# A decoder layer on eight cores: other engines and another order for copies, squares, scalings and loads

### What is the reference?

```python
h = rms_norm(x, g1); z = h @ w_in
lru_x, lru_gate, conf_a, conf_b = split(z, 4)          # 512 columns each
lru_x = causal_dwconv(lru_x, lru_conv_w, b)            # 4 taps: the short convolution
y_lru = rg_lru(lru_x, ...) * gelu(lru_gate)            # gates r, i: block products of lru_x
c = causal_dwconv(conf_a * sigmoid(conf_b), 31 taps)
c = silu(layer_norm(c))
x = x + concat(y_lru, c) @ w_out
q = rms_norm(x, g2) @ w_q; k, v = split(rms_norm(mem, gm) @ w_kv)
x = x + softmax(q k^T / 16) v @ w_o                    # 4 heads, 256 memory rows
g, u = split(rms_norm(x, g3) @ w_up)
x = x + (gelu(causal_dwconv(g, 3 taps)) * u) @ w_down
y = rms_norm(x, gf)
```

### What was edited?

- Short convolution: the copies of groups 2 and 3 go from VectorE to ScalarE, behind the exponential of groups 0 and 1 of the same tile. The copy of group 0 of the next tile stands ahead of zx of group 2.
- The squares of a later x tile and the scalings of w_in stand in other places of VectorE's program, mostly in the next tile.
- ScalarE squares the decay ahead of the norm's ln and exp, from tile 3 on.
- w_in's remaining columns are loaded in tiles 3 to 5, the v half of w_kv in tiles 6 and 7. The reload of x (on SyncE's queue) waits until w_out has landed.
- Half of the query products of blocks 3 and 4 are put between the transposes and the products with v of the block before.
- Last norm: GpSimd scales by gf ahead of the norm factor; ScalarE takes 6 of these scalings, VectorE 8 slices in place of 12, GpSimd multiplies three slices of the last block.

```diff
 def pe_G(h, t, j):
-    h.wait_ge(s_lxb, g + 1)
+    if j < 2:
+        h.wait_ge(s_lxb, 2 * t + j + 1)
+    else:
+        h.wait_ge(s_lxa, 2 * t + j - 1)
...
 def act_lru(h):
                     h.activation(out=ab[p][:, j, 0:W], in_=trb[g % 2][:, 0:W], func=AF.Exp, ...)
+                    if j < 2:
+                        h.wait_ge(s_c, g + 3)
+                        h.wait_ge(s_i, g + 1)
+                        h.activation(out=lxb[g % 2][:, 0:W], in_=PS[3 + (g + 2) % 3][:, 0:W],
+                                     func=AF.Copy).then_inc(s_lxa, 1)
...
+                if t < 3:
+                    for n in RS_AT(t):
+                        act_rs(h, n)
+                h.wait_ge(s_a, 4 * t + 4)
+                if t > 0:
+                    h.wait_ge(s_u, 4 * t)
+                h.activation(out=omb[:, :, 0:W], in_=ab[p][:, :, 0:W], func=AF.Square).then_inc(s_a2, 1)
+                if t >= 3:
+                    for n in RS_AT(t):
+                        act_rs(h, n)
...
 def dve_lru(h):          # tiles ahead of the core's own; n = t + 1
+                nx = NX(t)
                 dve_st(h, t, 0)
-                dve_lx(h, t, 2)
...
-                dve_lx(h, t, 3)
                 dve_st(h, t, 1)
...
+                else:
+                    for i in (range(4) if t - 1 == 2 else (2, 3)):
+                        dve_xsq(h, NX(t - 1), i)
+                if n == OWN0:
+                    dve_hT(h, OWN0)
+                if 7 <= t - 1 <= 10:
+                    dve_wg(h, 2 * t - 15)
                 dve_scan(h, t - 1, 0)
...
                 dve_st(h, t, 3)
+                elif n < OWN0:
+                    dve_xsq(h, nx, 0)
+                    dve_xsq(h, nx, 1)
...
                 dve_scan(h, t - 1, 3)
...
+                dve_lx(h, n, 0)
+                dve_zx(h, n, 2)
                 if 7 <= t <= 10:
-                    for k in (2 * t - 14, 2 * t - 13):
-                        h.tensor_scalar(out=WIN[:, k, 512:2048], ...)
-                dve_zx(h, n, 2)
-                if n < OWN0:
-                    dve_xsq(h, nx, 0)
-                dve_lx(h, n, 0)
-                if n < OWN0:
-                    dve_xsq(h, nx, 1)
+                    dve_wg(h, 2 * t - 14)
                 dve_zx(h, n, 3)
-                if n < OWN0:
-                    dve_xsq(h, nx, 2)
-                    dve_xsq(h, nx, 3)
                 dve_lx(h, n, 1)
...
 def pe_att(h):
             for u in range(5):
                 pe_T(h, u, 1)
+                if u in (2, 3):
+                    pe_q(h, u + 1, (4,))
                 pe_PV(h, u, 0)
...
                 pe_o(h, u, range(4, 8))
                 if u < 3:
-                    pe_q(h, u + 2, range(8))
+                    pe_q(h, u + 2, range(8) if u == 0 else range(4))
...
 def act_ffn(h):
             act_gelu(h, 119)
+            act_pre(h, 13, range(3))
             act_rsn(h, 13, DB["n", 13])
             act_sq(h, 14)
             act_rsn(h, 14, DB["n", 14])
+            act_pre(h, 14, range(5, 8))
...
 def dve_ffn(h):
-            dve_hn(h, 13, range(4, 8))
-            dve_hn(h, 14)
+            dve_hn(h, 13, range(5, 8))
+            dve_hn(h, 14, range(5))
...
 def pool_prog(h):
             for n in range(10, 13):
-                pool_fin(h, n, range(8))
-            pool_fin(h, 13, range(4))
+                pool_gf(h, n, range(8))
+                pool_rs(h, n, range(8))
+            pool_gf(h, 13, (3, 4))
+            pool_rs(h, 13, range(5))
+            pool_rs(h, 14, range(5, 8))
...
 def sp_prog(h):
             h.wait_ge(s_mixL, 20)
+            h.wait_ge(d_wout, 128)
```

More of the change, by code:

```diff
@@ L155, in build_nc @@
             sem(n) for n in ("s_xsq", "s_sx", "s_lnx", "s_rsb", "s_hT", "s_wgA", "s_wgD"))
-        s_z, s_zx, s_zh, s_c, s_lxb, s_r, s_i, s_th, s_ti, s_a, s_a2, s_sqh, s_sq, s_st, s_u, s_scan, s_hst = (
-            sem(n) for n in ("s_z", "s_zx", "s_zh", "s_c", "s_lxb", "s_r", "s_i", "s_th", "s_ti", "s_a", "s_a2", "s_sqh",
+        s_lxa, s_z, s_zx, s_zh, s_c, s_lxb, s_r, s_i, s_th, s_ti, s_a, s_a2, s_sqh, s_sq, s_st, s_u, s_scan, s_hst = (
+            sem(n) for n in ("s_lxa", "s_z", "s_zx", "s_zh", "s_c", "s_lxb", "s_r", "s_i", "s_th", "s_ti", "s_a", "s_a2", "s_sqh",
                              "s_sq", "s_st", "s_u", "s_scan", "s_hst"))
@@ L172, in build_nc @@
                              "s_oT", "s_o", "s_ax"))
-        s_fg, s_fg1, s_fin, s_aff, s_tap, s_ge, s_fu, s_hid, s_fd, s_fx = (
-            sem(n) for n in ("s_fg", "s_fg1", "s_fin", "s_aff", "s_tap", "s_ge", "s_fu", "s_hid", "s_fd", "s_fx"))
+        s_fg, s_fg1, s_pre, s_fin, s_aff, s_tap, s_ge, s_fu, s_hid, s_fd, s_fx = (
+            sem(n) for n in ("s_fg", "s_fg1", "s_pre", "s_fin", "s_aff", "s_tap", "s_ge", "s_fu", "s_hid", "s_fd", "s_fx"))
         d_fu = [sem("d_fu%d" % i) for i in range(6)]
@@ L296, in pe_gate @@
             if q == 0:
-                h.wait_ge(d_win1, 64)
+                h.wait_ge(d_win1, 96)
                 h.wait_ge(s_wgD, 12)
@@ L459, in act_lru @@
                                      func=AF.Copy).then_inc(s_kvA, 1)
-                for n in RS_AT(t):
-                    act_rs(h, n)
+                if t < 3:
[8 more added lines that the diff above has]
+                        act_rs(h, n)
                 if t == 3:
@@ L467, in act_lru @@
                     h.activation(out=rsm[:, :], in_=rsm[:, :], func=AF.Exp, scale=-0.5).then_inc(s_rsm, 1)
[L468 to L471, removed]
                 h.wait_ge(s_a2, t + 1)
@@ L578, in dve_kv, with dve_wg @@
                 h.tensor_copy(out=vv[:, mc, nh * 512:(nh + 1) * 512], in_=RB("kv", e)[:, :]).then_inc(s_kvD, 1)
+        NX = lambda t: t + 2 if t < 2 else t + 3
+        def dve_wg(h, k):
+            h.wait_ge(d_win1, 96)
+            h.tensor_scalar(out=WIN[:, k, 512:2048], in0=WIN[:, k, 512:2048], scalar1=P("g1", k), scalar2=None,
+                            op0=ALU.mult).then_inc(s_wgD, 1)
         def dve_lru(h):
@@ L640, in dve_lru @@
                 dve_st(h, t, 3)
+                if t == 2:
+                    for i in range(4):
+                        dve_xsq(h, 4, i)
+                elif n < OWN0:
+                    dve_xsq(h, nx, 0)
+                    dve_xsq(h, nx, 1)
                 if t <= 2:
-                    if t == 2:
-                        for i in range(4):
-                            dve_xsq(h, 4, i)
                     dve_zx(h, n, 0)
@@ L656, in dve_lru @@
                                                op0=ALU.mult, op1=ALU.mult).then_inc(s_mT, 1)
+                dve_lx(h, n, 0)
+                dve_zx(h, n, 2)
                 if 7 <= t <= 10:
-                    h.wait_ge(d_win1, 64)
-                    for k in (2 * t - 14, 2 * t - 13):
-                        h.tensor_scalar(out=WIN[:, k, 512:2048], in0=WIN[:, k, 512:2048], scalar1=P("g1", k), scalar2=None,
-                                        op0=ALU.mult).then_inc(s_wgD, 1)
-                nx = t + 2 if t < 2 else t + 3
-                dve_zx(h, n, 2)
-                if n < OWN0:
-                    dve_xsq(h, nx, 0)
-                dve_lx(h, n, 0)
-                if n < OWN0:
-                    dve_xsq(h, nx, 1)
+                    dve_wg(h, 2 * t - 14)
                 dve_zx(h, n, 3)
-                if n < OWN0:
-                    dve_xsq(h, nx, 2)
-                    dve_xsq(h, nx, 3)
                 dve_lx(h, n, 1)
@@ L675, in dve_lru @@
                     dve_kv(h, KV(t, 1))
-                if n + 1 == OWN0:
-                    dve_hT(h, OWN0)
                 if n == OWN0:
@@ L722, in pool_lru @@
                     load_k(h, WK, 0, t - 1, d_wk)
[L723 to L728, removed]
+                if t in (3, 4, 5):
+                    load_w(h, WIN, w_in, 512 * t - 1024, 512 * t - 1024, 512, d_win1)
+                if t in (6, 7):
+                    load_k(h, WV, 1024, t - 6, d_wv)
                 if t == NT - 1:
@@ L1020, in pe_att @@
                 pe_T(h, u, 1)
+                if u in (2, 3):
+                    pe_q(h, u + 1, (4,))
                 pe_PV(h, u, 0)
                 pe_T(h, u, 2)
+                if u in (2, 3):
+                    pe_q(h, u + 1, (5,))
                 pe_PV(h, u, 1)
                 pe_T(h, u, 3)
+                if u in (2, 3):
+                    pe_q(h, u + 1, (6,))
                 pe_PV(h, u, 2)
+                if u in (2, 3):
+                    pe_q(h, u + 1, (7,))
                 pe_PV(h, u, 3)
@@ L1088, in act_att @@
                     act_oT(h, u, hh)
+                    if u in (2, 3) and hh in (0, 2):
+                        evac_q(h, u + 1, (5 + hh,))
                 act_rsn(h, (2, 4, 6, 7, 8)[u], 7)
@@ L1095, in act_att @@
                 if u < 3:
-                    evac_q(h, u + 2, (1, 3, 5, 7))
+                    evac_q(h, u + 2, (1, 3, 5, 7) if u == 0 else (1, 3))
                 act_sq(h, 5 + u)
@@ L1144, in dve_att @@
                 late = u in (2, 3)
```

(63 more changed lines are left out.)

### What does the profiler show before the change?

The page is one execution under the profiler, slowest core; times in us unless marked ns, Lnnn a source line. Parts: engine busy times, 40 slices in busy tenths (PEclk is TensorE's granted clock), DMA queues, the critical chain, the costliest instruction groups (busy, mean ns, idle before and its releaser), DMA issues.

```text
span 1398.9 us, 21776 instructions; the slowest of 8 cores (1387.4 to 1398.9 us)
## 1 busy us (share of the span) xinstructions
PE 1245.7 (89%) x6760; PEld 649.7 (46%) x6760; DVE 886.6 (63%) x1548; ACT 650.4 (46%) x1087; POOL 270.7 (19%) x337
## 2 busy tenths in 40 slices
PE   4778797879999989999988978999999999999992
PEld 1223242334444445555545544455555555555551
DVE  5686888776667612444477576666666666666665
ACT  1768796666654733433444464222222222222562
POOL 3223244123135400000110010001010010100296
PEclk9899999899999999999999999999999999999997
DMA  9746584111200093007000064005022050500024
GB/s 134 103 62 105 77 120 54 25 25 24 27 1 1 3 199 101 1 1 121 1 1 1 1 103 79 1 0 91 1 41 50 1 91 1 83 9 1 17 93 132
DMA packets 55503, 69.46 MB, mean 50 GB/s; under 512 B 1888, under 2 KB 47072, under 8 KB 55392
## 3 DMA queue, kind: packets, MB, share of 16 engines
q0 software_dynamic: 44608, 51.12, 24.4%
q1 hardware_dynamic: 10784, 16.95, 4.2%
HBM read 110.80 MB, written 8.39 MB: 85 GB/s over the span
## 4 chain that ended last, share of the span: by engine, by line
PE 70%; DVE 11%; issue 6%; POOL 5%; ACT 4%; DMA 2%; DVEq 0%; POOLq 0%; ACTq 0%
PE ps L181 67%; POOL RX L1362 3%; DMA WS<-w_out 2%; POOL RX L1365 2%; DVE RX L492 1%; DVE mx L1103 1%; PE ps L287 1%; DVE RX L507 1%; PE ps L291 1%; DVE XTB L1178 1%; DVE TMP L527 1%; DVE XTB L536 1%; ACT WS L450 1%; ACT RX L427 1%; DVE TMP L550 1%
## 5 line engine op out<-in xcount | busy, mean ns | idle before, releaser
L181 PE MATMUL ps<-WS 128*128 128x410 bf16 (+1 forms) x1398 | 257.2, 340 | 8.9 <-DVE XTB L1045 5.3
L181 PE MATMUL ps<-WS,XTB 128*128 128x410 bf16 x1270 | 243.3, 338 | 11.0 <-DVE RX L1332 5.4
L181 PE MATMUL ps<-XTB,WS 128*128 128x416 bf16 (+2 forms) x1024 | 219.3, 367 | 0.1
L1285 ACT ACTIVATE KVR<-ps,pvs 128x410 f32<-128x410 f32 x120 | 83.0, 692 | 289.0 <-PE ps L181 289.0
L181 PE MATMUL ps<-MIXR,WS 128*128 128x410 bf16 (+2 forms) x992 | 188.1, 336 | 5.3 <-DMA WS<-w_out 4.8
L181 PEld LDWEIGHTS ps<-WS 128*128 128x128 bf16 x1398 | 136.5, 98 | 120.5 <-issue 15.5
L181 PEld LDWEIGHTS ps<-WS,XTB 128*128 128x128 bf16 x1270 | 122.9, 98 | 113.7 <-issue 19.8
L181 PE MATMUL ps<-TMP,WS 128*128 128x410 bf16 (+1 forms) x864 | 166.3, 339 | 3.4 <-DVE RX L1122 3.4
L181 PEld LDWEIGHTS ps<-XTB,WS 128*128 128x128 bf16 x1024 | 100.6, 101 | 105.7 <-issue 24.5
L1325 DVE TENSOR_TENSOR WS<-KVR,ps 128x410 bf16<-128x410 f32 x120 | 69.0, 575 | 110.0 <-ACT KVR L1290 108.8
L1332 DVE TENSOR_TENSOR RX<-ps,RX 128x410 f32<-128x410 f32 x240 | 131.3, 578 | 7.7 <-PE ps L181 5.6
(11 more groups left out here) (158 smaller groups left out, 1417.6 us busy)
## 6 DMA issues: line engine op xcount, KB each, us to landing
WS<-w_up POOLq DMA_DIRECT2D x24, 512.0 KB, 9.8
XTB<-xT POOLq DMA_DIRECT2D x22, 512.0 KB, 7.7
RX<-xT SPq DMA_DIRECT2D x5, 1640.0 KB, 27.7
y<-RX SPq DMA_DIRECT2D x16, 410.0 KB, 4.9
XTB<-w_down POOLq DMA_DIRECT2D x6, 1024.0 KB, 17.1
XTB<-xT POOLq DMA_DIRECT2D x10, 416.0 KB, 7.7
WS<-w_kv POOLq DMA_DIRECT2D x4, 1024.0 KB, 10.4
WS<-w_in POOLq DMA_DIRECT2D x4, 512.0 KB, 11.8
```

What stands on the lines that cost most here:

```text
L181: ins = h.matmul(out, l, r, start=(i == 0), stop=(i == len(pairs) - 1))
L1285: h.activation(out=acc[k % 4], in_=PS[k % 3][:, 2:2 + TU], func=AF.Identity, scale=P("fcw", 48 + hc), bias=P("fcb", hc)).then_inc(s_aff, 1)
```

### How fast was the old version?

| what | value |
|---|---|
| time, median of 3 | 1402.09 us (1400.23 to 1503.91) |
| profiled execution | 1400.39 us; span of the slowest core 1398.9 us (others from 1387.4) |
| busy: TensorE, VectorE, ScalarE, GpSimd | 1245.7, 886.6, 650.4, 270.7 us |
| 100 to 200 us: TensorE, VectorE, ScalarE, GpSimd | 83.6, 78.6, 82.2, 38.9 us; clock 0.93 |
| 200 to 300 us: the same | 77.7, 80.7, 67.0, 30.2 us; clock 0.90 |
| 700 to 900 us (attention): TensorE | 175.2 of 200 us |
| 900 to 1300 us (feed-forward): TensorE | 400 of 400 us; clock 1.00 |
| 1350 to 1399 us: TensorE, VectorE, GpSimd | 23.6, 27.0, 35.0 us |

### What was predicted before the run?

TensorE, busy 89% of the span, was taken as the bound, so only its waits could pay: 16 + 4 + 5 + 3 = 28 us, 1402.1 - 28 = 1374 us, 8 in 10 between 1358 and 1393.

### What happened to the run time?

The kernel now needs 4.5% less time.

| | before | after |
|---|---|---|
| median | 1401.16 us (1396.13 to 1503.91, 4 runs) | 1335.68 us (1334.98 to 1338.2, 4 runs) |
| ratio | | 0.9547, 95% interval 0.9517 to 0.9577 |
| profiled execution's span, slowest core | 1398.9 us | 1333.4 us |

What follows compares the result with a forecast made beforehand.

Steps and rivals of the forecast that it cites:

- the recurrence: TensorE's waits for VectorE's short-convolution copy, 41.1 us in 16; without one of 8.5 us, half of 32.6 us saved: 16 us.
- w_out's load: Loading x behind w_out gives w_out the DMA engines to itself; its 4.8 us wait falls by 4 us.
- the attention: Query products spread over the last attention blocks fill half of the waits for query and transposed copies: 5 us.
- the end: Last norm: VectorE multiplies four fewer slices at 994 ns; GpSimd drops scalings but takes three slices: 3 us, not 4.
- The 8.5 us wait: One of TensorE's 16 waits for the convolution copy, put at the start where loads rule, and left out.
- The other half stays: Half of the recurrence's 32.6 us remains: gate products alternate with ScalarE's tanh, and ScalarE gets two more copies a tile.
- The feared case: Recurrence: in-order ScalarE becomes the limit, 34 copies add 24 us, VectorE waits remain: 1414 us; slower by over 2%, 0.07.
- The two waits that the forecast named: In the last attention blocks, TensorE's waits for query copies and transposed copies, 5.3 and 5.0 us; half to be filled.

### Why was the forecast right in its direction and wrong in its size?

The forecast was 1374 us with a range from 1358 to 1393; the time is 1336 us, outside it. It took 16 us from the recurrence, 4 from w_out's load, 5 from the attention and 3 from the end. The traces have 41, 8, 7 and 11 us.

**The main cause.** VectorE's squares of bf16 x had stood in the stretch in which GpSimd multiplies, and were held up there: a pair took up to 6.75 us where 1.29 us is usual, 30 us too much in seven places. TensorE stood still behind them, and ran behind its waits at a lower clock. Moving the last two of four squares alone made the old kernel 28 us faster (1373.84 us). Putting them back alone cost the new kernel 49 us (1386.35 us).

**The step that failed** was the reading of the 41.1 us for which TensorE waited for copies of the short convolution. The forecast explained them by what stood ahead of the first copy, two scalings and the copy's own 0.70 us, and took half. That reason holds for ten of the sixteen waits, 0.7 to 1.9 us each and 13.9 us in all. The other six, 27.2 us, stood behind squares held up beside GpSimd's products, which the forecast didn't have. With the first copy alone put ahead the time didn't change (ratio 1.0018, 0.9986 to 1.0051), and most of the waiting moved to the second copy (35.4 us in 10). In the eighth tile the rows of the chain ahead of the copy sum to about 2 us; 26.3 us for that tile against 18.4 us for the one ahead of it needed another reason, and it stood in VectorE's timeline 2 us later: 5.77 us for two squares. The page before had a trace of it, too: a mean of 1088 ns for the squares, of which the usual one takes 680 ns. A smaller slip: the forecast took the two scalings for longer than the 1.13 us on the chain; VectorE's timeline has 1.13 us for both.

**The 8.5 us wait** was left out of the sum, as part of the start and of its loads. It isn't at the start: it ends at 154.17 us, in the tile in which the memory's norm is scaled. There 3.23 us of scalings and then a single square of 5.22 us, held up beside GpSimd's products, stood ahead of the first copy. With the last two squares alone moved it was still there (8.5 us); after the change, where the first copy is ahead of the squares, TensorE waits 2.7 us at that place.

**"The other half stays"**, because of ScalarE's tanh and its two further copies: it didn't. The wait fell to 3.8 us. The copies on ScalarE weighed almost nothing either way: alone they gave 5 us (ratio 0.9967, 0.9948 to 0.9985), and taken out of the new kernel they left it at 1332.43 us, no slower. The feared case, ScalarE as the limit, did not come: the new kernel waits for its tanh only 5.3 us ahead of the gate products.

**The clock** was not in the sum. Behind each of the six waits that followed a held square, the granted clock was 0.56 to 0.70 over the next 4 to 5 us, so that a stall was paid for twice; 9 of the recurrence's 41 us are products at the higher clock. A part of w_out's gain is of the same kind: the load's wait of 4.8 us is gone, and the first four groups of four products behind it took 1.52 to 1.57 us each before, and take 0.86 us now.

**w_out's load**: 4 us were forecast for a wait of 4.8 us, and it is gone, but it weighs less than that core's 7.7 us suggest. In the trace before only two of the eight cores have such a wait (4.8 and 4.6 us), the slowest among them. Their stage took 86.1 and 84.7 us, that of the others 78.4 to 78.6 us, and after the change it takes 76.7 to 78.4 us on all. The four variants of the old kernel have the wait on four or five cores each (up to 6.1 us), the new kernel and its two variants on none. So holding back the reload of x fits the gain, though it wasn't run alone, and a core without the wait gains next to nothing.

**The attention** became 6.7 us shorter, where 5 us were forecast: 5.8 us less idle time and 0.9 us of faster products. The two waits that the forecast named fell only from 10.3 to 7.6 us together; one for ScalarE's copies of the attention's output, which it didn't name, fell from 3.2 to 0.7 us. The attention's part wasn't run alone either.

**The end** was right in mechanism and mis-sized: 3 us forecast, 10.7 us by the traces, and with this part alone the old kernel ran in 1388.38 us (ratio 0.9897, 0.9878 to 0.9917). The forecast counted VectorE's slices. It left out that the stores are issued in order: behind the last product VectorE and GpSimd now end after 6.5 us where it was 11.2 us, on every core, and the last store lands 5.4 us behind them where it was 11.7 us (5.3 to 10.2 us over the eight cores, where it was 11.3 to 16.8 us). It also counted one of GpSimd's slices as turned into a plain multiply; in the code three of its four in the fourth block lose their scaling and a fifth is added there, and the scalings that it keeps no longer wait for the norm factor.

The squares moved alone leave 15 us of the recurrence's 41 us. Of these, 8 us are the tile of the first square that still collided (5.22 us for one). For the other 7 us the place of the first copy is argued and not shown: with the squares moved, ten waits of 0.7 to 1.9 us ahead of it remain, 13.7 us in all, and in the new kernel three are left, 3.8 us in all. The places of the weight scalings and ScalarE's square ahead of the norm's logarithm were not run by themselves.

### What carries over to other kernels?

When TensorE waits for a VectorE result, look at how long each VectorE instruction ahead of it took, not only at how many there are: a group whose mean is far above its usual duration may be held up, and the timeline of GpSimd at that time says by what. Find the place of a long wait in the timeline before giving it a cause. Before counting on a wait that ends, look whether the other cores have it. Put what VectorE reads from SBUF with two operands outside GpSimd's stretches, and what reads PSUM inside them. Where stores are issued in order from one queue, balance the engines that feed it by the order of the queue, not by their sums.

### What did the runs show of the hardware?

- In six places of the kernel before, bf16 products of VectorE with both operands in SBUF did not end before GpSimd's four f32 products did: 5.77 us for a pair that began 0.32 us into a stretch of 4.94 us, with 1.29 us usual. By the Trainium skill, page "SBUF — State Buffer", section "Who interferes with whom", a VectorE instruction with two SBUF inputs contends with a GpSimd instruction that reads SBUF, and one with at most one SBUF input doesn't, outside some faster modes. The traces agree on both: VectorE's instructions with one operand in PSUM kept their 0.69 us in the same stretch.
- They did not always meet in that way. A pair of 2.90 us took turns with GpSimd, whose four products took 6.54 us. And a square that began 0.10 us into a stretch kept its 0.69 us, while GpSimd's first product took 1.91 us where 1.26 us is usual (twice, at 174.55 and 192.95 us). What decides between these cases no run here shows.
- By the same page, section "Summary: rules for kernel authors", the second of two such instructions to issue is blocked until the first finishes. In the six places the hold lasted over all four GpSimd products in a row (4.9 us, about 1.25 us each), and a square did not get in between them; in the place with turns it did.
- VectorE's scalings at the end (both tensors in SBUF, f32) took 0.95 to 0.99 us on average beside GpSimd, and GpSimd's own scalings 1.64 to 1.65 us in place of 1.31 to 1.32 us: there both advanced.
- After a wait of 3.44 us of TensorE, five products took 2.40 us and not 1.34 us. Behind the six waits of 2.3 to 8.5 us that followed a held square the granted clock was 0.56 to 0.70; a wait of 1.83 us at 211.03 us had the next five products at their usual 1.34 us.
